# Last merge stage in seven quarter-matrix products a panel, with the residual stream reloaded

### What is the reference?

```python
for l in range(DEPTH):                      # 2 layers, SEQ 512, D_MODEL 1024
    h = _rms_norm(x, pre_norm_g[l])
    proj = jnp.einsum('bsd,de->bse', h, w_in[l])
    ...
    yd = _diff_branch(qd, kd, vd, gd, ...)
    ys = jnp.stack([ya, yb, yc, yd], axis=2)
    yproj = jnp.einsum('bsnw,nwd->bsnd', ys, w_branch[l])
    gates = jax.nn.sigmoid(merge + b_merge[l])
    merged = jnp.sum(gates.reshape(bsz, s, N_BRANCH, d) * yproj, axis=2)
    out = jnp.einsum('bsd,de->bse', merged, w_out[l])
    x = x + _rms_norm(out, post_norm_g[l])
```

### Which lines change?

In the eight panels of the last merge stage of each layer, the 1,024 x 256 weight panel and the 512-row activation are seen as 2 x 2 quarter matrices (even and odd row tiles, halves of the columns and of the tokens), and the panel is formed as seven products of quarters instead of eight (Strassen's scheme in Winograd's form), each with the same three float16 terms: 84 products of 256 columns in place of 48 of 512. GpSimd makes four sums of weight quarters for each panel and, once per layer, four sums of quarters of hT (in four early slots) and of the difference mixer's output (in four slots before the stage); ScalarE and VectorE split seven quarters of weights per panel, and the sums of activations. VectorE puts the products together. In a slot TensorE goes through P1 and P7, P3 of the panel before, P6, P4 of the panel before, P2 and P5; P3 and P4 of the last panel stand behind the first step of the output projection. The sums of hT lie where the residual stream lay, so that is loaded again before the end of the layer; in the second layer it is first stored to memory. The loads of w_out move to other slots, and the cosine and sine tables are loaded again for the second layer. The diff is cut to its core.

```diff
+FAST = range(SLOT[("mg", 12)], SLOT[("br", 15)] + 1)
+FAST0 = FAST[0]
+OUT_AFTER = {FAST0 - 2: (OUT0, OUT0 + 1), FAST0 - 1: (OUT0 + 3,), OUT0 - 1: (OUT0 + 2,)}
+LATE = OUT0 + 2
...
-    LOADS += [_p] + ([OUT0 + _p - (OUT0 - 7)] if OUT0 - 7 <= _p < OUT0 - 3 else [])
+    LOADS += [_p, *OUT_AFTER.get(_p, ())]
...
+PIECES = {**{p: 7 for p in FAST}, LATE: 4}
+QUADS = ("B11", "T3", "T2", "B21", "T1", "B22", "T4")
+PAIRS_H = SLOT[("z", 0)]
+PAIR_Y = {SLOT[("mg", 8)] + 2 + k: k for k in range(3)}
+OUT_TILES = (1, 0, 3, 2, 5, 4, 7, 6)
...
+        T13 = [v.rearrange("p (t k n) -> p t k n", t=2, k=4) for v in (Y[:, 3072:4096], Y[:, 7168:8192])]
+        sumsH = xres[:, :, :].rearrange("p q n -> p (q n)").bitcast(F16).rearrange("p (s h k n) -> p s h k n", s=4, h=2, k=4)
+        sumsY = X[:, 8192:11264].bitcast(F16).rearrange("p (s h k n) -> p s h k n", s=3, h=2, k=4)
...
+        def stage_quarters(n):
+            return stage[:, n % NS].rearrange("p (k r) (j n) -> p r j k n", r=2, j=2)
+        def quad(p, name):
+            i = QUADS.index(name)
+            return near[p % NB][:, i] if i < 4 else far[p % NB][:, i - 4]
+        def quad_source(p, name):
+            v = stage_quarters(LOAD_OF[p])
+            return {"B11": v[:, 0, 0], "B21": v[:, 1, 0], "B22": v[:, 1, 1], "T1": T13[p % 2][:, 0], "T3": T13[p % 2][:, 1],
+                    "T2": T2, "T4": T4}[name]
...
+                sp.wait_ge(s["tile_done"], at("tile_done", 2 * (OUT0 - 1), layer))
+                for q in range(ST):
+                    kept_x = xkeep[q * P:q * P + P, :] if layer > 0 else x[0, q * P:q * P + P, :]
+                    sp.dma_start(xres[:, q, :], kept_x).then_inc(x_in[q], 16)
...
+                def product(p, name, weight, a, al, bank, opens, closes):
+                    pe.wait_ge(s["lo_done"], at("lo_done", quad_ready(p, weight), layer))
+                    w = quad(p, weight)
+                    for k in range(4):
+                        mm(bank, w[:, 0, k, :], a[:, k, :], opens and k == 0, False)
+                        mm(bank, w[:, 0, k, :], al[:, k, :], False, False)
+                        last = mm(bank, w[:, 1, k, :], a[:, k, :], False, closes and k == 3)
+                    return last
+                def whole_and_sums(p):
+                    if PANELS[p][0] == "mg":
+                        return hT[:, 0], hT[:, 1], [(sumsH[:, i, 0], sumsH[:, i, 1]) for i in range(4)]
+                    return Y_HI[1], Y_LO[1], [(sumsY[:, i, 0], sumsY[:, i, 1]) for i in range(3)] + [(sumsY4[:, 0], sumsY4[:, 1])]
...
+                        first_products(p)
+                        if p > FAST0:
+                            third_product(p - 1)
+                        sixth_product(p)
+                        if p > FAST0:
+                            fourth_product(p - 1)
+                        last_products(p)
...
+                def quad_hi(p, name):
+                    n = LOAD_OF[p]
+                    if name == "B11":
+                        act.wait_ge(load[n % NS], at("load0", 16 * (n // NS), layer))
+                    if name in ("T3", "T2", "T4"):
+                        act.wait_ge(s["sums_made"], at("sums_made", sums_of(p, {"T3": 1, "T2": 2, "T4": 3}[name]), layer))
+                    if p < FAST0 + NB:
+                        if name == "B11":
+                            act.wait_ge(s["tile_done"], at("tile_done", 2 * (p - NB + 1), layer))
+                    elif name in ("B22", "T4"):
+                        act.wait_ge(s["tile_done"], at("tile_done", 2 * (p - NB) + (1 if name == "B22" else 2), layer))
+                    else:
+                        of = {"B11": "P1", "T3": "P7", "T2": "P6", "B21": "P2", "T1": "P5"}[name]
+                        act.wait_ge(s["products"], at("products", product_done(p - NB, of), layer))
+                    copy(quad(p, name)[:, 0], quad_source(p, name), WS).then_inc(s["hi_done"], 1)
+                def pair_hi(n):
+                    act.wait_ge(s["pair_sum"], at("pair_sum", n + 1, layer))
+                    if n == 0 and layer == 0:
+                        act.wait_ge(s["xn_ready"], at("xn_ready", 4, 0))
+                    if n == 0 and layer > 0:
+                        act.wait_ge(s["x_kept"], at("x_kept", 64, layer - 1))
+                    if n < 4:
+                        copy(sumsH[:, :, 0, n, :], sums_h).then_inc(s["pair_hi"], 1)
+                    else:
+                        copy(sumsY[:, :, 0, n - 4, :], sums_y[:, 0:3])
+                        copy(sumsY4[:, 0, n - 4, :], sums_y[:, 3]).then_inc(s["pair_hi"], 1)
...
+                def quad_lo(p, name):
+                    q = quad(p, name)
+                    dve.wait_ge(s["hi_done"], at("hi_done", quad_ready(p, name), layer))
+                    stt(q[:, 1], quad_source(p, name), WS, q[:, 0], ALU.mult, ALU.subtract).then_inc(s["lo_done"], 1)
+                def pair_lo(n):
+                    dve.wait_ge(s["pair_hi"], at("pair_hi", n + 1, layer))
+                    if n < 4:
+                        tt(sumsH[:, :, 1, n, :], sums_h, sumsH[:, :, 0, n, :], ALU.subtract).then_inc(s["pair_lo"], 1)
+                    else:
+                        tt(sumsY[:, :, 1, n - 4, :], sums_y[:, 0:3], sumsY[:, :, 0, n - 4, :], ALU.subtract)
+                        tt(sumsY4[:, 1, n - 4, :], sums_y[:, 3], sumsY4[:, 0, n - 4, :], ALU.subtract).then_inc(s["pair_lo"], 1)
...
+                def combine(p, which):
...
+                        a, b = beside, p1
+                        a, b = chain, p7
+                        a, b = side, u1[p % 2]
+                    tt(room(p, which), a, b, ALU.add).then_inc(s["combined"], 1)
...
+                def weight_sums(p):
+                    v, t13 = stage_quarters(LOAD_OF[p]), T13[p % 2]
+                    n = LOAD_OF[p]
+                    pool.wait_ge(load[n % NS], at("load0", 16 * (n // NS), layer))
+                    if p == FAST0:
+                        pool.wait_ge(s["df_y"], at("df_y", 8, layer))
+                    else:
+                        pool.wait_ge(s["sums_made"], at("sums_made", sums_of(p - 1, 3), layer))
+                    if p >= FAST0 + 2:
+                        pool.wait_ge(s["lo_done"], at("lo_done", quad_ready(p - 2, "T1"), layer))
+                    tt(t13, v[:, :, 1], v[:, 0], ALU.subtract).then_inc(s["sums_made"], 1)
+                    pool.wait_ge(s["sums_made"], at("sums_made", sums_of(p, 1), layer))
+                    if p > FAST0:
+                        pool.wait_ge(s["lo_done"], at("lo_done", quad_ready(p - 1, "T2"), layer))
+                    tt(T2, v[:, 1, 1], t13[:, 0], ALU.subtract).then_inc(s["sums_made"], 1)
+                    pool.wait_ge(s["sums_made"], at("sums_made", sums_of(p, 2), layer))
+                    if p > FAST0:
+                        pool.wait_ge(s["lo_done"], at("lo_done", quad_ready(p - 1, "T4"), layer))
+                    tt(T4, v[:, 1, 0], T2, ALU.subtract).then_inc(s["sums_made"], 1)
...
+                def pair_sums(n):
+                    if n > 0:
+                        pool.wait_ge(s["pair_sum"], at("pair_sum", n, layer))
+                    if n < 4:
+                        v, sums_n = whole_h, sums_h
+                        pool.wait_ge(s["rope_hi"], at("rope_hi", 2, layer))
+                        pool.wait_ge(s["rope_lo"], at("rope_lo", 2, layer))
+                        link(tt(v, hT[:, 0, 2 * n:2 * n + 2, :], hT[:, 1, 2 * n:2 * n + 2, :], ALU.add))
+                    elif n < 7:
+                        k, v, sums_n = n - 4, whole_y, sums_y
+                        pool.wait_ge(s["df_y"], at("df_y", 6, layer))
+                        pool.wait_ge(s["y_lo"], at("y_lo", 16 + 2 * k + 2, layer))
+                        link(tt(v, Y_HI[1][:, 2 * k:2 * k + 2, :], Y_LO[1][:, 2 * k:2 * k + 2, :], ALU.add))
+                    else:
+                        v, sums_n = dy, sums_y
+                    if n > 0:
+                        pool.wait_ge(s["pair_lo"], at("pair_lo", n, layer))
+                    a11, a12, a21, a22 = v[:, 0, 0:PW], v[:, 1, 0:PW], v[:, 0, PW:S], v[:, 1, PW:S]
+                    s1, s2, s3, s4 = (sums_n[:, i] for i in range(4))
+                    link(tt(s1, a21, a22, ALU.add))
+                    link(tt(s2, s1, a11, ALU.subtract))
+                    link(tt(s3, a11, a21, ALU.subtract))
+                    tt(s4, a12, s2, ALU.subtract).then_inc(s["pair_sum"], 1)
...
                 for p in range(NP):
+                    if PAIRS_H < p <= PAIRS_H + 4:
+                        pair_hi(p - PAIRS_H - 1)
+                    if p - 1 in PAIR_Y:
+                        pair_hi(4 + PAIR_Y[p - 1])
+                    if p in FAST:
+                        fast_slot(p)
+                        continue
+                    if p == OUT0:
+                        merged_hi(3)
...
                 for p in range(NP):
+                    if PAIRS_H < p <= PAIRS_H + 4:
+                        pair_lo(p - PAIRS_H - 1)
```

(229 more changed lines are left out.)

143 lines of the change are left out of this document (125 added, 18 removed).

### Where does the old version spend its time?

How to read it: one execution, slowest core, us unless ns; L and a number is a source line. 1 busy time by engine, 2 the same in 40 slices (tenths; PEclk the granted TensorE clock), 3 DMA queues, 4 the chain that set the end, 5 groups by cost and what they waited for, 6 DMA issues and landing times.

```text
span 1896.2 us, 27766 instructions
## 1 busy us (share of the span) xinstructions
PE 1864.3 (98%) x11048; PEld 995.5 (52%) x11048; DVE 1171.9 (62%) x1455; ACT 997.8 (53%) x1872; POOL 373.9 (20%) x248
## 2 busy tenths in 40 slices
PE   7999999999999999999999999999999999999998
PEld 4446765455455554544454466554554555545443
DVE  6777556577337777644367865655773477875432
ACT  5784454456335666543368745544652356664421
POOL 0322021212212232111003230111122231221110
PEclk9999999999999999999999999999999999999999
DMA  6225224377435565434222252354663445554421
GB/s 193 89 89 162 100 101 139 102 171 176 128 94 145 134 155 140 113 133 147 60 67 89 84 167 84 105 150 124 169 160 121 123 123 146 130 130 127 162 79 45
DMA packets 314667, 235.17 MB, mean 124 GB/s; under 512 B 138320, under 2 KB 303146, under 8 KB 314538
## 3 DMA queue, kind: packets, MB, share of 16 engines
q1 hardware_dynamic: 314538, 233.39, 42.8%
HBM read 182.96 MB, written 2.16 MB: 98 GB/s over the span
## 4 chain that ended last, share of the span: by engine, by line
PE 75%; DVE 7%; ACT 6%; issue 4%; DMA 3%; POOL 3%; SPq 2%; DVEq 0%; ACTq 0%; POOLq 0%
PE PS L610 75%; DVE wsp L1358 2%; DVE Y L1361 1%; ACT wsp L1018 1%; POOL Y L1739 1%; POOL X L1739 1%; DMA Y<-Y 1%; DMA X<-X 1%; DVE X L1361 1%; SPq L522 1%; SPq L583 1%; ACT Y L1095 1%; ACT Y L1096 1%; DMA stage<-w_in 1%; DVE ys L1541 1%
## 5 line engine op out<-in xcount | busy, mean ns | idle before, releaser
L610 PE MATMUL PS<-hT,wsp 128*128 128x512 f16 (+2 forms) x4968 | 1082.1, 376 | 9.4 <-DVE wsp L1358 4.8
L610 PEld LDWEIGHTS PS<-hT,wsp 128*128 128x128 f16 x4968 | 477.4, 98 | 572.0 <-issue 13.9
L1358 DVE SCALAR_TENSOR_TENSOR wsp<-stage,wsp 128x2048 f16<-128x2048 f32 x148 | 351.1, 2373 | 148.4 <-ACT wsp L1018 146.2
L610 PE MATMUL PS<-ys,wsp 128*128 128x512 f16 x1536 | 339.4, 379 | 0.0
L1018 ACT ACTIVATE wsp<-stage 128x2048 f16<-128x2048 f32 x148 | 281.1, 1899 | 47.8 <-PE PS L610 43.6
L610 PEld LDWEIGHTS PS<-ys,wsp 128*128 128x128 f16 x1536 | 149.4, 98 | 178.5 <-issue 3.4
L610 PE MATMUL PS<-wsp,hT 128*128 128x256 f16 x1728 | 194.2, 273 | 0.0
L610 PEld LDWEIGHTS PS<-wsp,hT 128*128 128x128 f16 x1728 | 169.1, 98 | 23.3 <-issue 2.3
L1739 POOL TENSOR_TENSOR X<-X,K 128x1024 f32<-128x1024 f32 x26 | 63.9, 2458 | 418.0 <-DMA X<-X 418.0
L1739 POOL TENSOR_TENSOR M<-M,T 128x512 f32<-128x512 f32 x48 | 67.3, 1406 | 278.4 <-DVE T L1358 278.3
L1361 DVE TENSOR_TENSOR Y<-Y 128x512 f32<-128x512 f32 (+6 forms) x106 | 84.7, 824 | 55.3 <-ACT Y L1082 35.2
(11 more groups left out here) (195 smaller groups left out, 1864.2 us busy)
## 6 DMA issues: line engine op xcount, KB each, us to landing
stage<-w_in SPq DMA_DIRECT2D x120, 1024.0 KB, 5.2
stage<-w_branch SPq DMA_DIRECT2D x32, 1024.0 KB, 5.4
X<-X SPq DMA_DIRECT2D x120, 128.0 KB, 2.4
stage<-w_out SPq DMA_DIRECT2D x8, 1024.0 KB, 5.4
Y<-sums SPq DMA_DIRECT2D x8, 512.0 KB, 6.0
M<-sums SPq DMA_DIRECT2D x8, 512.0 KB, 6.3
Y<-T SPq DMA_DIRECT2D x32, 128.0 KB, 2.5
Y<-Y SPq DMA_DIRECT2D x24, 128.0 KB, 4.3
```

The costliest lines, as they stand in the source:

```text
L610: return pe.matmul(o, a, b, start=start, stop=stop, skip_group_check=True)
L1358: return dve.scalar_tensor_tensor(out=o, in0=a, scalar=c, in1=b, op0=op0, op1=op1)
```

### What were the times without the change?

| what | value |
|---|---|
| time, median of 3 runs | 1898.06 us (1896.8 to 1899.18) |
| profiled execution: span (its own time) | 1896.2 us |
| TensorE busy | 1864.3 us, 98% |
| VectorE busy | 1171.9 us, 62% |
| ScalarE busy | 997.8 us, 53% |
| GpSimd busy | 373.9 us, 20% |
| chain that ended last, TensorE products | 75% of the span |
| last merge stage of the first layer, 825.5 to 908.2 us | TensorE 82.70 of 82.70 us, VectorE 35.11, ScalarE 29.18, GpSimd 10.95 |
| granted TensorE clock in that stretch | 1.00 |
| load of a weight panel (1 MB), issue to landing | 5.2 us |

### What was expected?

The prediction took the last merge stage to be bound by TensorE. It summed 1898 - 19 saved by quarter products + 28 (26 of waits outside the stage, 2 inside) = 1907 us, range 1886 to 1920.

### Faster or slower?

Slower: a run takes 3.4% more time than it did.

The change made the kernel slower: 1964.5 us (median of 4, 1960.7 to 1965.5) against 1898.6 us, ratio 1.034, 95% interval 1.033 to 1.036. The forecast was 1907 us, 1886 to 1920.

A forecast was written before the change was run, and what follows sets the result against it.

The forecast's parts named there:

- the waits outside the merge stage: Slots before the last merge stage: waits for sums and weight splits cost about 13 us a layer, 26 in all.
- Seven quarter products save 1.19 us a panel, 19.0 us in all.: Last merge stage, TensorE: 84 products of 256 columns take 9.17 us against panels 10.36 us apart; sixteen panels save 19.0.
- Inside the stage 2 us are added.: Last merge stage: 2 us added to the forecast sum, with no source given.
- ScalarE and VectorE wait at the head of their slots for the mixer's sums, about 1 us in the first and 9 in the second.: Slots before the stage: splits wait for GpSimd's sums; TensorE stalls near 1 us, then loses about 9 us.
- Three weight splits in one slot hold up the head norm by 3 us.: Slot after the mixer waits: two staging buffers at 5.2 us a load feed three splits, delaying the head norm about 3 us.

### Why was the prediction wrong?

The kernel went from 1898.6 to 1964.5 us. The direction was right, and for the reason given, as the waits outside the merge stage, with the slow products behind them, cost more than the quarter products save; the size was not: 66 us where 9 were forecast. The main cause of the measured outcome, and of the miss, is GpSimd's sums of weight quarters inside the merge stage. They hold VectorE up while they run, VectorE falls behind with its splits and combinations, and TensorE waits. Left out, on top of a kernel that takes the splits of the mixer's sums later in their slots, they brought the time from 1940.9 to 1903.3 us; made but not used, they brought it to 1952.8 us.

- *Seven quarter products save 1.19 us a panel, 19.0 us in all.* This step held: without the weight sums the eight panels and the first output row took 83.7 us where the kernel before takes 93.2, 9.5 us a layer.
- *Inside the stage 2 us are added.* This is the step that failed. Against those 83.7 us the change as made takes 104.4 us in the first layer, 20.7 us more (22.1 in the second), 42.8 us in all. The forecast gave no source for its 2 us, and named neither the weight sums nor what they do to VectorE: with GpSimd busy 55.8 of 104.4 us a split of 128x512 takes up to 2.84 us in place of 0.68. Nor did it name the wait for the split of the mixer's fourth sums, a gap of 8.3 us inside the second panel. That gap is inside the 20.7; with those sums made earlier and split earlier it went, but the stage still took 103.7 us, because VectorE was late with a combination instead.
- *ScalarE and VectorE wait at the head of their slots for the mixer's sums, about 1 us in the first and 9 in the second.* The mechanism held, the size was too small: the slots fell back by 3.3 and 11.0 us in the first layer. With the splits taken at the end of the slots the gaps of TensorE behind ScalarE's exponentials went from 23.3 to 2.7 us in all, and the kernel took 1940.9 us.
- *Three weight splits in one slot hold up the head norm by 3 us.* The mechanism held, the size was half: the gap was 3.07 us, but the stage began another 6.2 us late, as the products behind the gap ran at the lower clock. On top of the late splits, with the third weight split moved a slot on, that gap shrank from 5.28 to 1.70 us and one of 7 us opened a slot later, and the time went from 1940.9 to 1945.9 us.
- Not foreseen at all: 3.0 us that the first layer had lost ahead of the attention slots. New gaps of 0.93, 0.48 and 0.48 us lie in the slots where the sums of hT are made; that those sums cause them was not tried.

The balance of the first layer, from the starts of the same products in the two traces: 3.0 + 14.3 + 6.2 us outside the stage, 20.7 inside, less 9.5 saved, is 34.7 us; the first output row ended 34.6 us later than before. The second layer adds 31.4 us to make the 66.0. Over both layers some 42 us were lost outside the stage, where 26 were forecast, and 42.8 inside it, where 2 were. Even without the weight sums, and with the late splits, the kernel took 1903.3 us, more than before: the gap at the head norm and others outside the stage are left.

A split with both inputs in SBUF that began 0.35 us behind a GpSimd sum ended just behind that sum, after 2.84 us against 0.68 alone; the combinations that read PSUM took 412 to 421 ns on average, with GpSimd's sums and without. The Trainium skill, page "SBUF — State Buffer", section "Who interferes with whom", says that the pair of ports that VectorE shares with GpSimd is an exclusive lock, that a VectorE instruction with two inputs in SBUF contends with a GpSimd instruction that reads SBUF, and that a VectorE instruction with at most one input in SBUF (outside its two-port modes) does not contend. The traces agree. The forecast could have drawn on it: seven splits a panel are of the first kind, and GpSimd was given about 5 us of sums for each panel of 9.2 us, beside the accumulations that it had.

### What carries over to other kernels?

When work moves to an engine that stands idle, add its time to that of the engine it holds up, and not only to its own: in this stage, 83.7 us long without the weight sums, VectorE's 60.9 us and the 55.8 us of GpSimd with the sums did not fit side by side, though each is shorter than the stage. Count the operations of VectorE with both inputs in SBUF; the combinations that read PSUM were not held up. A wait at the head of an in-order slot delays everything behind it in the slot; look for what the producer itself has in front of it. And when a transfer, not the order, is what is late, moving its consumer only moves the gap.

### What did the runs show of the hardware?

A gap costs more than its length. Granted clock of TensorE in the kernel after, in the gap of the attention slots and behind it (windows, TensorE alone: stretch and length, busy us and count, clock, DMA share, GB/s):

```profile
795.00:802.30 7.30, 0.00 (x0) 0.61 0.00 1
802.40:805.00 2.60, 1.53 (x11) 0.50 0.00 0
...
808.00:812.00 4.00, 4.00 (x21) 1.00 0.52 53
```

The clock fell from the upper level (2.4 GHz) to the lower (1.2 GHz) while TensorE had nothing to do, and products behind the gap ran at half speed until it rose again. The same can show behind gaps of only 2.9 us, but need not. In the kernel after, twelve quarter products behind such a gap took 2.74 us where they take 1.47. In the kernel that takes some splits later in their slots, one gap of 2.93 us left them at 1.48 us, and a later one of 2.94 us did not:

```profile
891.28 1.48 PE L709 MATMUL PS<-Y 128*128 128x256 f16 x12 [2.93 <-DVE T L1676]
...
914.21 2.74 PE L709 MATMUL PS<-Y 128*128 128x256 f16 x12 [2.94 <-DVE T L1676]
```

The hold between VectorE and GpSimd goes both ways: a sum of 128x512 on GpSimd took 1.27 us alone and 1.60 us beside VectorE's splits, but it was VectorE's operations that were stretched most, up to about four times.
